# The gated residual add of the last stage on TensorE, in PSUM, with the final products two token tiles behind

## The edit

TensorE gets the sum: it multiplies the identity with x2 into two PSUM banks, in advance for the first four tiles, then adds the identity times the gated expert sum. Five tiles share four pairs of banks, so tile 4 waits until the final product of tile 0 has read its own. ScalarE squares from PSUM, and the final product reads PSUM. VectorE's order is new: the expert sum of tile t, the small rms operations of tile t - 1, the gate product of tile t, the final product of tile t - 2.

```diff
@@ -1143,6 +1143,27 @@
         turn_act(2 * pairs - 1)
         down(1, 2 * pairs - 1)
 
+        def residual(t):
+
+            if t == 2:
+                pe.wait_ge(y_act, 2 * pairs)
+                pe.wait_ge(y_dve, 2 * pairs)
+            if t >= 4:
+                pe.wait_ge(f_out, t - 3)
+            for q in range(2):
+                pe.matmul(psum[:, 2 * (t % 4) + q, :], ident[:, :], x2[:, t, q * 512:(q + 1) * 512], start=True, stop=False)
+
+        for t in range(4):
+            residual(t)
+        for t in range(NT):
+            pe.wait_ge(f_gated, t + 1)
+            for q in range(2):
+                mm = pe.matmul(psum[:, 2 * (t % 4) + q, :], ident[:, :], yo[:, t, q * 512:(q + 1) * 512], start=False,
+                               stop=True)
+            mm.then_inc(f_sum, 1)
+            if t == 2:
+                residual(4)
+
 
     @block.scalar
     def _(act):
@@ -1532,7 +1553,8 @@
             if t:
                 n = t - 1
                 act.wait_ge(f_sum, n + 1)
-                act.activation(fsq[:, :], yo[:, n, :], ACT.Square, accum_out=rms[:, n:n + 1]).then_inc(f_ss, 1)
+                act.activation(fsq[:, :], flat[:, 1024 * (n % 4):1024 * (n % 4) + D], ACT.Square,
+                               accum_out=rms[:, n:n + 1]).then_inc(f_ss, 1)
                 act.wait_ge(f_inv, n + 1)
                 act.activation(rms[:, 8 + n:9 + n], rms[:, 8 + n:9 + n], ACT.Sqrt).then_inc(f_rstd, 1)
         act.wait_ge(cout_st, 32 * len(CHAINS))
@@ -1947,24 +1969,25 @@
         y_right(1, pairs - 1, 2 * pairs - 1)
 
         dve.wait_ge(gate2_in, 48)
-        for t in range(NT + 1):
+        for t in range(NT + 2):
             if t < NT:
                 v = min(t, 1)
                 dve.wait_ge(f_scaled, t + 1)
                 dve.scalar_tensor_tensor(out=yo[:, t, :], in0=yb[:, t, :], scalar=wgt[:, t, 1:2], in1=ya[:, t, :],
                                          op0=MUL, op1=ADD).then_inc(f_both, 1)
-                dve.wait_ge(f_both, t + 1)
-                dve.tensor_tensor(yo[:, t, :], yo[:, t, :], bg2[:, v, :], MUL).then_inc(f_gated, 1)
-                dve.wait_ge(f_gated, t + 1)
-                dve.tensor_tensor(yo[:, t, :], yo[:, t, :], x2[:, t, :], ADD).then_inc(f_sum, 1)
-            if t:
+            if 1 <= t <= NT:
                 n = t - 1
                 dve.wait_ge(f_ss, n + 1)
                 then(dve.tensor_scalar(rms[:, 8 + n:9 + n], rms[:, n:n + 1], 1.0 / D, EPS, MUL, ADD))
                 dve.reciprocal(rms[:, 8 + n:9 + n], rms[:, 8 + n:9 + n]).then_inc(f_inv, 1)
+            if t < NT:
+                dve.wait_ge(f_both, t + 1)
+                dve.tensor_tensor(yo[:, t, :], yo[:, t, :], bg2[:, v, :], MUL).then_inc(f_gated, 1)
+            if t >= 2:
+                n = t - 2
                 dve.wait_ge(f_rstd, n + 1)
-                dve.scalar_tensor_tensor(out=yo[:, n, :], in0=yo[:, n, :], scalar=rms[:, 8 + n:9 + n], in1=gfb[:, :],
-                                         op0=MUL, op1=MUL).then_inc(f_out, 1)
+                dve.scalar_tensor_tensor(out=yo[:, n, :], in0=flat[:, 1024 * (n % 4):1024 * (n % 4) + D],
+                                         scalar=rms[:, 8 + n:9 + n], in1=gfb[:, :], op0=MUL, op1=MUL).then_inc(f_out, 1)
 
     top.close()
 
```

## What the kernel has to compute

```python
# x: residual after sub-layer 1; 1 prompt tile and 4 sample tiles of 128 tokens, D_MODEL = 1024
h2 = rms_norm(x, p['norm2_g']) * (1 + scale2) + shift2
x = x + gate2 * hier_moe(h2, p)       # top-1 group, top-2 of 4 experts in it, SwiGLU experts
...
def rms_norm(x, g):
    y = x32 * lax.rsqrt(jnp.mean(x32 * x32, axis=-1, keepdims=True) + EPS)
    return (y * g.astype(jnp.float32)).astype(x.dtype)
...
y_prompt = rms_norm(xp, norm_final_g)
y_sample = rms_norm(xs, norm_final_g)
```

## The kernel as it stood

| what | value |
|---|---|
| time, median of 3 runs | 849.92 us (848.55 to 851.86) |
| the profiled execution's own time | 851.85 us |
| its span | 850.0 us |
| last matmul starts | 805.84 us |
| first pass of the last stage on VectorE starts | 819.16 us |
| last final product starts | 845.67 us, for 1.28 us |

### One profiled run, no edit

One profiled execution on the slowest core, in us unless ns is written; L12 is line 12 of the kernel. 1 busy time (PEld: TensorE's weight loads), 2 busy tenths in 40 slices (PEclk: granted clock), 3 DMA queues, 4 the chain that ended last, 5 costly groups with the idle time before them and its releaser, 6 DMA issues.

```text
span 850.0 us, 11682 instructions
## 1 busy us (share of the span) xinstructions
PE 719.3 (85%) x4453; PEld 623.5 (73%) x4453; DVE 529.4 (62%) x768; ACT 353.7 (42%) x467; POOL 228.6 (27%) x128
## 2 busy tenths in 40 slices
PE   3859999999998999999999999984498999999700
PEld 1559999999777877888889997873377777777500
DVE  1262999999275545633445564565777777777447
ACT  4442222434133333344355122134377777777333
POOL 3002422223000000000000000000389999996240
PEclk9969999999899999999999999995599999999955
DMA  9901444465315523533334405232589999999273
GB/s 339 381 5 51 149 149 150 149 223 175 103 14 106 106 21 99 105 121 115 116 103 131 143 31 223 99 118 106 212 338 409 379 397 381 391 396 389 117 271 123
DMA packets 83469, 157.99 MB, mean 186 GB/s; under 512 B 10853, under 2 KB 62401, under 8 KB 78657
## 3 DMA queue, kind: packets, MB, share of 16 engines
q1 hardware_dynamic: 64848, 124.40, 42.4%
q10 hardware_dynamic: 14544, 18.29, 6.2%
q0 software_dynamic: 4032, 14.68, 4.8%
HBM read 141.98 MB, written 20.62 MB: 191 GB/s over the span
## 4 chain that ended last, share of the span: by engine, by line
PE 58%; DVE 12%; issue 11%; ACT 10%; DMA 6%; ACTq 2%; SPq 0%; DVEq 0%; POOL 0%; POOLq 0%
PE psum L810 30%; PE psum L1054 6%; PE psum L1012 4%; PE psum L448 3%; ACT w_h L1440 3%; PE psum L764 3%; PE psum L948 2%; ACT xh L1470 2%; DVE w_l L1891 2%; PE psum L872 2%; DMA w_raw<-in_w_in 1%; DMA down_raw<-in_w_e_down 1%; PE psum L919 1%; DMA w_raw<-in_w_ada 1%; DVE yy L1916 1%
## 5 line engine op out<-in xcount | busy, mean ns | idle before, releaser
L810 PE MATMUL psum<-hh,w_h 128*128 128x320 f32 x640 | 153.9, 322 | 4.8 <-issue 2.0
L810 PE MATMUL psum<-hh,w_l 128*128 128x320 f32 x640 | 147.5, 312 | 0.0
L810 PE MATMUL psum<-hl,w_h 128*128 128x320 f32 x640 | 147.4, 312 | 0.0
L810 PEld LDWEIGHTS psum<-hh,w_h 128*128 128x128 f32 x640 | 106.9, 192 | 11.0 <-issue 7.5
L1891 DVE TENSOR_TENSOR w_l<-w_raw,w_h 128x2048 fp32r<-128x2048 f32 x36 | 100.5, 2795 | 18.6 <-ACT w_h L1440 18.6
L1631 DVE SCALAR_TENSOR_TENSOR psum<-conv,taps,psum 128x760 f32<-128x760 f32 x106 | 107.6, 1015 | 3.6
L810 PEld LDWEIGHTS psum<-hl,w_h 128*128 128x128 f32 x640 | 108.7, 191 | 0.0
L810 PEld LDWEIGHTS psum<-hh,w_l 128*128 128x128 f32 x640 | 108.6, 190 | 0.0
L596 POOL COPY slot_b<-slot_i 128x1 int32 (+1 forms) x18 | 3.2, 180 | 385.2 <-DVE slot_i L547 385.2
L756 POOL TENSOR_TENSOR w_l<-w_raw,w_h 128x2048 fp32r<-128x2048 f32 x9 | 41.7, 4637 | 162.4 <-ACT w_h L1154 162.4
L617 POOL TENSOR_TENSOR down_l<-down_raw,down_h 128x2048 fp32r<-128x2048 f32 x17 | 79.4, 4668 | 18.9 <-ACT down_h L1435 18.2
(11 more groups left out here) (324 smaller groups left out, 1386.9 us busy)
## 6 DMA issues: line engine op xcount, KB each, us to landing
w_raw<-in_w_ada SPq DMA_DIRECT2D x20, 1024.0 KB, 7.5
w_raw<-in_w_in SPq DMA_DIRECT2D x20, 1024.0 KB, 11.2
w_raw<-in_w_e_gate SPq DMA_DIRECT2D x18, 1024.0 KB
w_raw<-in_w_e_up SPq DMA_DIRECT2D x18, 1024.0 KB, 8.6
down_raw<-in_w_e_down SPq DMA_DIRECT2D x18, 1024.0 KB, 11.3
y_d<-yy ACTq DMA_DIRECT2D x18, 512.0 KB, 7.8
y_d<-in_x_sample SPq DMA_DIRECT2D x10, 512.0 KB, 7.1
w_more<-in_w_ada SPq DMA_DIRECT2D x4, 1024.0 KB, 10.7
```

The source lines that it names most:

```text
L810: mm = pe.matmul(psum[:, p + q, 0:HALF], w, r[:, k, q * HALF:(q + 1) * HALF], start=(k == 0 and x == 0), stop=(k == KT - 1 and x == 2))
```

## Timing with the edit

Run time went up by 0.59%.

| | before | after |
|---|---|---|
| median of 20 runs | 848.54 us | 853.62 us |
| ratio, 95% interval | | 1.0059 (1.0035 to 1.0083) |
| the profiled execution: its own time, its span | 851.85, 850.0 us | 852.46, 850.6 us |
| last stage: start of the first pass on VectorE to end of the last final product | 819.16 to 846.95, 27.8 us | 815.35 to 847.56, 32.2 us |

The kernel became slower by 0.59%, which is 5.0 us (3.0 to 7.0). The two profiled spans differ by 0.6 us only: the profiled execution of after started its last expert matmul 3.2 us earlier than that of before (802.68 against 805.84 us), and nothing that was changed runs ahead of there. The length of the stage itself is the better measure of one execution: 4.4 us longer.

What follows compares the result with a forecast made beforehand. VectorE was taken to bound the last stage. The longer tile loop and an extra final product made it about 9 us later; full clock for the fourth and fifth pairs left about 6 us, giving 856.0 us, range 851.5 to 860.0.

Steps and rivals of the forecast that it cites:

- VectorE sets the end of the kernel before: Last stage, first gated sum to last product: VectorE busy nearly without a gap, 5.5 us per token tile, TensorE idle.
- The price of a pair: Two plain-FP32 products of 512 columns on TensorE per tile: 1.7 us at full clock, 3.4 us at half.
- The pair lies inside the loop: Last stage: next gate product waits behind pair, square and small rms operations; about 6.5 us a tile where before had 5.5.
- Two final products at the end in place of one: End of last stage: two final products of 1.28 us each stand behind the fifth square instead of one.
- Part comes back: 10 us of unbroken TensorE work may bring the fourth and fifth pair to full clock, 1.7 us less each.
- The strongest way to the other side: Clock rises at first pair and stays: loop 4.9 us, gain eaten by first table load and two final products; about 850 us.
- The sum: Whole last stage: about 9 us later, about 6 us after the clock's return; 856.0 us, chance of slower 0.70.

## Afterwards

### Why the prediction was right

The main cause of the measured loss is that two plain-FP32 products stand between one tile's gate product and the next tile's. VectorE lost 6.2 us of adds and waits 11.2 us more, and the last stage grew from 27.8 to 32.2 us. It takes both halves. With VectorE's new order but its add kept, the kernel took 846.18 us, ratio to before 0.9954 (0.9927 to 0.9982). With the add on TensorE but VectorE's old order it took 846.29 us, ratio 0.9993 (0.9964 to 1.0023). With both it takes 853.62 us, ratio 1.0059 (1.0035 to 1.0083). It also takes the length of the products. With the change as it is but bf16 products in their place the kernel took 842.38 us, ratio 0.9926, and with TensorE held at full clock by redundant products 848.17 us, ratio 0.9985.

Point by point:

- VectorE sets the end of the kernel before. Right: beyond the start of the stage it waited 1.3 us in 27.8.
- The price of a pair, worked out from other plain-FP32 products of the kernel: 1.7 us at full clock and 3.4 at half, 0.2 more with its fill. Right: 1.98 and 3.78 us, 0.1 to 0.2 us more than I had. With bf16 in place of FP32 a pair took 0.60 us at full clock. The Trainium skill, FP8 and Floating Point Precision, section TensorE Precision Notes, counts four passes through the array for true FP32; the trace agrees: less the fill of the last record (0.17 us: it lasts 0.59 us where records start 0.43 us apart), 1.81 against 0.43 us, a ratio of 4.2.
- The pair lies inside the loop, so a tile takes 6.5 us at half clock and 4.9 us at full. Right: between starts of gate products 6.56 us and 6.49 us where the pair was at half clock, 4.70 us where it was at full.
- Two final products at the end in place of one, at 1.28 us more. Only half right: the last two do take 2.46 us together, back to back, behind the last rms operations at 845.02 us. But the first of them covers the wait for the square root that stood there before. From the fifth square, its sum read, to the end of the last product it is 2.8 us against 2.1 before, so the term is 0.7 us and not 1.28.
- Part comes back: the clock rises in the unbroken work of the third pair, the residual pair of tile 4 and the fourth pair, and the fourth and fifth pair run at full clock. Right for the rise and for the fourth pair: the granted clock was 0.50 up to 835.4 us, inside the residual pair, and 1.00 from 836.0 us on, and the fourth pair took 1.98 us. Wrong for the rest of it. The clock fell again while the fifth pair ran, which took 2.42 us. It had also risen behind the first pair (1.00 from 823.0 us), so that the second began at full clock; it fell during that pair too, which took 2.79 us and not 3.78. Against what I had put that is 0.4 us lost and 1.0 us gained, the second by luck. The first pair, after 8 us of idle TensorE, met half; with TensorE kept at work through the stage all five met full. The Trainium skill, TensorE: Matmul & The Clock Gate, section What's actually happening, says that the default state is throttled and that activity releases the throttle. The trace agrees for the rises, which came in or behind work; the two falls came while TensorE was at work, and what set them off is not shown.
- The strongest way to the other side was a clock that rises at the first pair and stays, which I put at about 850 us, level with before. With TensorE kept at work, so that the clock did stay, the kernel took 848.17 us, ratio 0.9985 (0.9960 to 1.0010), level within the interval.
- The sum: about 6 us later, 856.0 us. Measured 5.0 us, 853.62 us. As the base of 20 runs is 848.54 us and mine was 849.92, 1.4 us of the 2.4 us of difference is the base. One part of the working does not add up: I put the fifth square 6.3 us later and one more final product at 1.28 us, which is 7.6 us, and called it about 9. From my own tiles of 6.5 us the fifth square comes 7.7 us later, so about 9 is the sum and 6.3 the slip. Less the 3.4 us for two pairs at full clock that puts the fifth square 4.3 us later; measured from the end of the first gate product it was 3.7 us later, and the stage as a whole 4.4 us longer, not 5.6.

One thing the prediction did not price: the new order of VectorE is worth something by itself. The wait for the square root disappears and a tile falls from 5.53 to 5.03 us; alone it made the kernel 0.46% faster (0.18 to 0.73). Nor did it need to come with the add on TensorE, whose loss hid it.

A trap in reading the profile of after: the chain of waits that ended last (start us, us) gives the residual pair of tile 4 a share.

```profile
830.03 3.78 PE psum L1161 x4
833.81 2.77 PE psum L1154 x4
836.58 1.94 PE psum L1161 x4
```

It looks as if those 2.77 us delayed the fourth pair. But the gate product which that pair needs began at 835.26 and ended at 836.47, and the pair began at about 836.5 us. The residual work filled time that was spare, and the path through the square and VectorE was as long to within 0.1 us.

### What to carry to other kernels

Before an operation is moved from a busy engine to an idle one, write down the ring that closes from one tile to the next and see what each engine can do while the other works. What counts is not the idle engine's load but whether its latency, with its clock as it will be, fits under the other work: here it was 3.2 us (full) to 5.0 us (half) from the end of a gate product to the rms operations, against 2.4 us of VectorE's own work to cover it in the new order and 4.3 us in the old. A placement of the wait that costs little for a short producer (the bf16 pair, 23.0 us of stage) loses for a long one (32.2 us). And test the parts of a change alone: here the reordering was a gain of 0.46% that the other half buried.

### What the runs showed of the hardware that I had not expected

- Short bursts of TensorE work in a stage otherwise idle meet different clocks within one execution: 0.50, 0.69, 0.50, 1.00 and 0.80 mean granted clock in the five pairs. Twice the clock fell from full to half while such a burst ran. Redundant products in the gaps held it at 1.00 in every pair, and a pair then took 1.98 to 1.99 us.
- Reading the operand from PSUM was no dearer here than from SBUF. The final product of 128x1024 took 1277 ns in the median from PSUM and 1285 from SBUF, the square 1024 and 1042 ns. For VectorE the Trainium skill, VectorE: DVE Perf Modes, section Why PSUM operands drop a tier, has any FP32 operation with a PSUM operand at the 1x rate; the two medians agree with a rate that was no higher from SBUF.
